# Attention of a streaming encoder: head pairs side by side in column tiles, probabilities stationary

**Trace summary.** One profiled execution on the slowest core, in us unless ns is written; L12 is line 12 of the kernel. 1 busy time (PEld: TensorE's weight loads), 2 busy tenths in 40 slices (PEclk: granted clock), 3 DMA queues, 4 the chain that ended last, 5 costly groups with the idle time before them and its releaser, 6 DMA issues.

```text
span 740.8 us, 6068 instructions; the slowest of 8 cores (734.8 to 740.8 us)
## 1 busy us (share of the span) xinstructions
PE 572.4 (77%) x2384; PEld 235.7 (32%) x2384; DVE 51.3 (7%) x122; ACT 45.0 (6%) x81; POOL 12.7 (2%) x25
## 2 busy tenths in 40 slices
PE   3999999999999999969666666566656566666664
PEld 2566663333336673323121222111211111111111
DVE  3321110000001201011000000000000000000001
ACT  1100001010012110110000010000000000000000
POOL 1000000000000101000000000000000000000000
PEclk9999999999999859998999999999999999999998
DMA  8999999999999968999999999999999999999981
GB/s 249 334 333 325 334 328 326 337 339 334 338 336 330 337 212 244 330 328 334 329 330 334 336 338 335 336 333 337 338 333 340 332 341 335 333 336 337 339 309 44
DMA packets 34714, 236.15 MB, mean 319 GB/s; under 512 B 4197, under 2 KB 5477, under 8 KB 6656
## 3 DMA queue, kind: packets, MB, share of 16 engines
q1 hardware_dynamic: 32224, 231.36, 93.5%
q10 hardware_dynamic: 1808, 2.13, 1.0%
q0 software_dynamic: 656, 2.29, 0.9%
HBM read 234.77 MB, written 0.99 MB: 318 GB/s over the span
## 4 chain that ended last, share of the span: by engine, by line
SPq 48%; PE 41%; DMA 7%; issue 2%; DVE 1%; ACT 0%; DVEq 0%; ACTq 0%
SPq L376 47%; PE ps L442 18%; PE ps L522 8%; PE ps L425 7%; DMA w_raw<-w_ff 4%; DMA w_raw<-w_k 3%; PE ps L527 1%; PE ps L648 1%; PE ps L636 1%; PE ps L656 1%; PE ps L671 1%; PE ps L649 1%; PE ps L536 1%; PE ps L546 1%; PE ps L457 0%
## 5 line engine op out<-in xcount | busy, mean ns | idle before, releaser
L442 PE MATMUL ps<-w_raw,z_t 128*64 128x512 f32 x432 | 106.1, 608 | 65.7 <-DMA w_raw<-w_ff 65.7
L442 PE MATMUL ps<-w_raw,h_n 128*64 128x512 f32 x440 | 105.4, 600 | 57.1 <-DMA w_raw<-w_ff 57.1
L442 PE MATMUL ps<-w_raw,ht 128*64 128x512 f32 x384 | 86.8, 597 | 0.0
L442 PEld LDWEIGHTS ps<-w_raw,z_t 128*64 128x64 f32 x432 | 31.1, 137 | 139.3 <-issue 139.3
L425 PE MATMUL ps<-ht,w_raw 128*128 128x272 f32 x256 | 63.0, 406 | 13.4 <-DMA w_raw<-w_k 13.4
L442 PEld LDWEIGHTS ps<-w_raw,h_n 128*64 128x64 f32 x440 | 31.3, 136 | 126.2 <-issue 126.2
L425 PEld LDWEIGHTS ps<-ht,w_raw 128*128 128x128 f32 x256 | 49.7, 196 | 25.8 <-issue 15.5
L522 PE MATMUL ps<-w_raw,ht 128*128 128x512 f32 x128 | 57.0, 598 | 0.0
L442 PEld LDWEIGHTS ps<-w_raw,ht 128*64 128x64 f32 x384 | 25.8, 136 | 53.4 <-issue 53.3
L522 PEld LDWEIGHTS ps<-w_raw,ht 128*128 128x128 f32 x128 | 23.7, 190 | 32.5 <-issue 32.5
L1104 DVE TENSOR_TENSOR normed<-ps,per_token 128x512 f32<-128x512 f32 x2 | 1.4, 692 | 387.2 <-ACT stage L853 387.2
(11 more groups left out here) (165 smaller groups left out, 234.5 us busy)
## 6 DMA issues: line engine op xcount, KB each, us to landing
w_raw<-w_ff SPq DMA_DIRECT2D x109, 1024.0 KB, 34.7
w_raw<-w_g SPq DMA_DIRECT2D x32, 1024.0 KB, 23.6
more_raw<-w_ff SPq DMA_DIRECT2D x19, 1024.0 KB, 34.0
w_raw<-w_out SPq DMA_DIRECT2D x13, 1024.0 KB, 16.6
w_raw<-w_k SPq DMA_DIRECT2D x8, 1024.0 KB, 32.3
w_raw<-w_q SPq DMA_DIRECT2D x8, 1024.0 KB, 33.5
w_raw<-w_v SPq DMA_DIRECT2D x8, 1024.0 KB, 21.3
w_raw<-w_u SPq DMA_DIRECT2D x8, 1024.0 KB, 22.4
```

The lines of the kernel that those rows point to most:

```text
L442: last = pe.matmul(out[c * BLK:(c + 1) * BLK, :], stationary(k), raw[:, cols], start=(k == 0), stop=(k == nk - 1))
```

**Old kernel.**

- time before, median of 3 runs: 767.9 us (741.38 to 771.74)
- time of the profiled execution: 742.71 us
- its span, slowest core: 740.8 us
- TensorE matmuls busy: 572.4 us, 77% of the span
- VectorE, ScalarE, GpSimd busy: 51.3, 45.0, 12.7 us
- moved by DMA: 236.15 MB, mean 319 GB/s
- mean granted TensorE clock: 0.966 to 0.974 of full, by core

**Reference program.**

```python
# one layer: D_MODEL 2048, 16 heads of 64, ATTN_W 1024, D_FF 8192, all float32
# prompt: 1 stream of 256 frames; sample: 8 streams of 16 new frames, each with 256 cached ones
def forgetting_attend(q, k, v, cq, ck, qpos, kpos):
    s = jnp.einsum('bqhd,bkhd->bhqk', q, k).astype(jnp.float32) * SCALE
    bias = jnp.transpose(cq, (0, 2, 1))[..., :, None] - jnp.transpose(ck, (0, 2, 1))[..., None, :]
    mask = kpos[None, :] <= qpos[:, None]
    s = jnp.where(mask, s + bias, -jnp.inf)
    p = jax.nn.softmax(s, axis=-1)
    return jnp.einsum('bhqk,bkhd->bqhd', p.astype(v.dtype), v)
...
h = rmsnorm(x, g_mix_pre)
q, k, v, logf, u, ga, gb = split_projection(h, w_in, b_f)     # one matrix, 2048 x 8208
a_out = fox_prompt(q, k, v, logf)                             # or fox_sample: cached + new keys
pooled = multi_scale_pool(u_hist, u, pos)                     # trailing means over 2, 4, 8, 16 frames, less the frame
br_a = a_out @ w_attn_up
br_b = grouped(pooled @ w_pool) * pool_scale
m = sigmoid(ga) * br_a + sigmoid(gb) * br_b
x = x + rmsnorm(m @ w_out, g_mix_post)
h = rmsnorm(x, g_ffn_pre)
x = x + rmsnorm(square(relu(h @ w_ff1)) @ w_ff2, g_ffn_post)
```

**Change tried.** Scores: the two head pairs of a prompt tile, or the four of a sample tile, are written to column tiles of their own (rows of 64 or 32 of the same bank) and no longer summed over zero-padded queries; the bias products come first. Values: the turned probabilities of a pair are the stationary side (64 or 32 columns) and the values move (128 columns), in column tiles side by side; the result has queries on the partitions. ScalarE copies it to SBUF, TensorE turns it in six transposes (jobs at_p and at_s, in banks 6 and 7), and ScalarE copies the blocks into a_t. The second natural-order product, the pooling product, one gate copy and the first pool product change their places in the order.

```diff
--- before.py
+++ after.py
@@ -124,9 +124,9 @@
     3: ["k3", "k7", "v1_t0", "s2", "s5", "pv_s", "up1", "norm1", "last1"],
     4: ["q", "u", "g3", "out0", "ff2_0"],
     5: ["g0", "g1", "g2", "out1", "ff2_1"],
-    6: ["ssq", "f_rows", "cum_p", "q_t", "s0", "s3", "pt_p0", "pt_s", "pooled", "scale0", "m_t0", "post0", "x2_t0",
+    6: ["ssq", "f_rows", "cum_p", "q_t", "s0", "s3", "pt_p0", "pt_s", "pooled", "scale0", "at_p", "m_t0", "post0", "x2_t0",
         "z_t0", "z_t2", "z_t4", "z_t6"],
-    7: ["rcol", "f", "cum_s", "s1", "s4", "pt_p1", "pt_n", "pv_p", "scale1", "m_t1", "post1", "x2_t1",
+    7: ["rcol", "f", "cum_s", "s1", "s4", "pt_p1", "pt_n", "pv_p", "scale1", "at_s", "m_t1", "post1", "x2_t1",
         "z_t1", "z_t3", "z_t5", "z_t7"],
 }
 JOB = {name: (b, n) for b, names in JOBS.items() for n, name in enumerate(names)}
@@ -242,12 +242,13 @@
     c_rows = place("c_rows_sb", [ROWS, C_ROWS.width], F32, PROB)
 
     Q = top[0]
-    q_p = place("q_p", [P, RT_P, 2, 2, 2, OWN])
-    q_s = place("q_s", [P, RT_S, 4, 4, 2, QS])
+    q_p = place("q_p", [P, RT_P, 2, 2, OWN])
+    q_s = place("q_s", [P, RT_S, 4, 2, QS])
     hist = place("hist_sb", [HIST, POOLW], F32, Q)
     m_tok = place("m_tok", [P, 2, HALF], F32, Q)
     m_n = place("m_n", [P, KD, BLK], F32, Q + 4 * KB)
 
+    top[0] = max(top[0], Q + 8 * KB)
     SG = top[0]
     sg = place("sg", [P, 4, HALF])
     br = place("br", [P, 2, HALF])
@@ -453,7 +454,7 @@
             def turn(job, source):
 
                 out = claim(job)
-                for b in range(4):
+                for b in range(source.shape[1] // P):
                     last = pe.transpose(out[:, b * P:(b + 1) * P], source[:, b * P:(b + 1) * P], ident)
                 last.then_inc(full(job), 1)
 
@@ -531,23 +532,23 @@
             def scores(tile):
                 out = claim(f"s{tile}")
                 if tile < RT_P:
-                    o = out[:, 0:SEQ]
+                    pe.matmul(out[:, 0:SEQ], head_sel(tile), negc_p[:, :], start=True, stop=False)
+                    pe.matmul(out[:, OTHERS:SEQ], c_small[:, C_SMALL["row_p"]], c_small[:, C_SMALL["tri_p"]],
+                              start=False, stop=False)
                     for b in range(2):
-                        pe.matmul(o, q_p[:, tile, b].rearrange("p b e t -> p (b e t)"), kt_p[:, 2 * tile + b, :],
-                                  start=(b == 0), stop=False)
-                    pe.matmul(o, head_sel(tile), negc_p[:, :], start=False, stop=False)
-                    last = pe.matmul(out[:, OTHERS:SEQ], c_small[:, C_SMALL["row_p"]], c_small[:, C_SMALL["tri_p"]],
-                                     start=False, stop=True)
+                        last = pe.matmul(out[b * 2 * OWN:(b + 1) * 2 * OWN, 0:SEQ],
+                                         q_p[:, tile, b].rearrange("p e t -> p (e t)"), kt_p[:, 2 * tile + b, :],
+                                         start=False, stop=True)
                 else:
-                    o = out[:, 0:SKEYS]
                     a = tile - RT_P
+                    pe.matmul(out[:, 0:SKEYS], head_sel(tile), negc_s[:, :], start=True, stop=False)
+                    pe.matmul(out[:, PAST:SKEYS], c_small[0:QS, C_SMALL["row_s"]],
+                              c_small[0:QS, C_SMALL["tri_s"]], start=False, stop=False)
                     pe.wait_ge(kc_landed, 16)
                     for b in range(4):
-                        pe.matmul(o, q_s[:, a, b].rearrange("p b e t -> p (b e t)"), kt_s[:, 4 * a + b, :],
-                                  start=(b == 0), stop=False)
-                    pe.matmul(o, head_sel(tile), negc_s[:, :], start=False, stop=False)
-                    last = pe.matmul(out[:, PAST:SKEYS], c_small[0:QS, C_SMALL["row_s"]],
-                                     c_small[0:QS, C_SMALL["tri_s"]], start=False, stop=True)
+                        last = pe.matmul(out[b * 2 * QS:(b + 1) * 2 * QS, 0:SKEYS],
+                                         q_s[:, a, b].rearrange("p e t -> p (e t)"), kt_s[:, 4 * a + b, :],
+                                         start=False, stop=True)
                 last.then_inc(full(f"s{tile}"), 1)
 
             def pooled():
@@ -621,32 +622,34 @@
             gates(29)
             turned_prompt(0)
             turned_prompt(1)
+            natural(1)
             gates(30)
-            natural(1)
             turned_stream()
+            pooled()
             gates(31)
-            pooled()
 
             out = claim("pv_p")
             for job in ("v0_t0", "v0_t1", "v1_t0", "v1_t1", "pt_p0", "pt_p1"):
                 wait_read(pe, job)
-            for pair in range(PAIRS):
-                tile, b = divmod(pair, 2)
+            for tile in range(RT_P):
                 for t in range(2):
-                    last = pe.matmul(out[:, pair * 2 * OWN:(pair + 1) * 2 * OWN], v_p[:, t, pair * P:(pair + 1) * P],
-                                     pt_p[:, tile, t, b * 2 * OWN:(b + 1) * 2 * OWN], start=(t == 0), stop=(t == 1))
+                    for b in range(2):
+                        rows, pair = slice(b * 2 * OWN, (b + 1) * 2 * OWN), 2 * tile + b
+                        last = pe.matmul(out[rows, tile * P:(tile + 1) * P], pt_p[:, tile, t, rows],
+                                         v_p[:, t, pair * P:(pair + 1) * P], start=(t == 0), stop=(t == 1))
             last.then_inc(full("pv_p"), 1)
             out = claim("pv_s")
             pe.wait_ge(vc_landed, 16)
             for job in ("v_nat0", "v_nat1", "pt_s", "pt_n"):
                 wait_read(pe, job)
-            for pair in range(PAIRS):
-                a, b = divmod(pair, 4)
-                o = out[:, pair * 2 * QS:(pair + 1) * 2 * QS]
-                cols, dims = slice(b * 2 * QS, (b + 1) * 2 * QS), slice(pair * P, (pair + 1) * P)
-                for t in range(2):
-                    pe.matmul(o, vc[:, t, dims], pt_s[:, a, t, cols], start=(t == 0), stop=False)
-                last = pe.matmul(o, v_s[:, dims], pt_n[:, a, cols], start=False, stop=True)
+            for a in range(RT_S):
+                for t in range(3):
+                    for b in range(4):
+                        rows, pair = slice(b * 2 * QS, (b + 1) * 2 * QS), 4 * a + b
+                        dims = slice(pair * P, (pair + 1) * P)
+                        old = t < 2
+                        last = pe.matmul(out[rows, a * P:(a + 1) * P], pt_s[:, a, t, rows] if old else pt_n[:, a, rows],
+                                         vc[:, t, dims] if old else v_s[:, dims], start=(t == 0), stop=(t == 2))
             last.then_inc(full("pv_s"), 1)
 
             def spread(job, name, half):
@@ -660,8 +663,7 @@
             for half in range(2):
                 spread(f"scale{half}", "pool_scale", half)
 
-            wait_read(pe, "pooled")
-            for half in range(2):
+            def pool(half):
                 job = f"pool{half}"
                 out = claim(job)
                 raw = weights(INDEX["pool", half])
@@ -672,11 +674,19 @@
                                          raw[:, cols], start=(kk == 0), stop=(kk == 1))
                 last.then_inc(full(job), 1)
 
+            wait_read(pe, "pooled")
+            pool(0)
+            wait_read(pe, "pv_p")
+            turn("at_p", stage[:, 0, :])
+            wait_read(pe, "pv_s")
+            turn("at_s", stage[:, 1, 0:2 * P])
+            pool(1)
+
             def attended(k):
                 return a_t[:, k, :]
 
-            wait_read(pe, "pv_p")
-            wait_read(pe, "pv_s")
+            wait_read(pe, "at_p")
+            wait_read(pe, "at_s")
             columns("up0", "up", 0, 0, 4, PAIRS, attended)
             columns("up1", "up", 4, 0, 2, PAIRS, attended)
             pe.wait_ge(m_ready, 1)
@@ -810,7 +820,6 @@
             gate(2)
             for tile in range(6):
                 softmax(tile)
-            gate(3)
             act.wait_ge(pads_zero, 1)
             wait_full(act, "pooled")
             nc.scalar.copy(p_t[:, :, 0:NT],
@@ -824,8 +833,12 @@
                     last = nc.scalar.copy(a_t[dims, :, t0:t0 + width], o[dims, :, e * width:(e + 1) * width])
                 last.then_inc(free(job), 1)
 
-            attended("pv_p", OWN, 0)
-            attended("pv_s", QS, OWN)
+            gate(3)
+            wait_full(act, "q_t")
+            wait_full(act, "pv_p")
+            nc.scalar.copy(stage[:, 0, :], bank("pv_p")).then_inc(free("pv_p"), 1)
+            wait_full(act, "pv_s")
+            nc.scalar.copy(stage[:, 1, 0:2 * P], bank("pv_s")[:, 0:2 * P]).then_inc(free("pv_s"), 1)
 
             def spread(job, half):
                 wait_full(act, job)
@@ -836,6 +849,8 @@
             act.wait_ge(u_stored, 32)
             for half in range(2):
                 spread(f"scale{half}", half)
+            attended("at_p", OWN, 0)
+            attended("at_s", QS, OWN)
 
             def turned_merged(half):
                 wait_full(act, f"m_t{half}")
@@ -1000,10 +1015,10 @@
```

(8 more changed lines are left out.)

**Forecast.** The weight stream was taken as the bound: 8 us saved on values and 5 on scores, less transposes and copies, nearly close its 10.4 us hole, taking 742.7 to about 732 us; range 727 to 760 us.

**After the run.** New time over old: 0.9845, so faster.

| | before | after |
|---|---|---|
| median of 4 runs | 756.97 us (741.38 to 771.74) | 731.38 us (728.83 to 734.03) |
| profiled execution | 742.71 us | 730.68 us |
| its span | 740.8 us | 728.6 us |
| TensorE matmuls busy | 572.4 us | 557.3 us |
| mean DMA rate over the span | 319 GB/s | 324 GB/s |

The ratio of the times, undisturbed runs against undisturbed runs, is 0.9845 (95% interval 0.982 to 0.9869): 1.55% faster. The two medians of the table can't be divided: in some executions of before, and in most of those on the two chips of the experiments, some cores ended some 25 us later, with a granted clock of 0.84 from 60 to 200 us where a trace was kept, so the ratio leaves such executions of before out.

What follows compares the result with a forecast made beforehand.

Steps and rivals of the forecast that it cites:

- The bound: Whole kernel: the weight stream bounds it almost everywhere, with DMA engines busy at 334 GB/s outside one hole.
- the ceiling: Attention stage, 268 to 284 us: only 10.4 us of idle stream can be won; further TensorE savings become waits for weights.
- The value products: Prompt and stream value products on TensorE: 19.8 us (about 18.5 end to end) fall to 11 us, 8 us saved.
- The scores and the additions: Attention on TensorE: scores save 5 us; six transposes add about 1 us, ScalarE copies out and back 1 to 2 us.
- How much earlier the first weight slots come free: After the attention stage: raw slots are freed 11 to 14 us earlier, against 10.4 us of hole.
- The 0.5 us of hole that the prediction left over: Weight stream at the attention stage: the hole nearly closes, with perhaps 0.5 us left.
- The way to a slower kernel: Attention: narrow tiles don't overlap, records cost as now, ScalarE round trip stands open; hole grows 4 us, to 746 us.
- The range: Whole kernel time: 727 to 760 us, the upper end set far away because earlier times spread from 741.4 to 771.7.
- the sum's own figure: Whole kernel: time falls from 742.7 to about 732 us, by 1.4%.

**Why the prediction was right about the hole and wrong about the value products.**

The main cause of the measured 1.55% (ratio 0.9845, 0.982 to 0.9869) is that a hole in the weight stream closed. The kernel before let its DMA engines stand still for 10.4 us (share 0.35 from 268 to 284 us), since TensorE worked through the attention while all raw slots were full. With the change the share is 1.00 there, and the profiled execution went from 742.71 to 730.68 us. When the value products of the changed kernel were done four times over, with nothing else changed, the hole rose from 1.0 us (two cores) to 9.8 us (median of six) and the median span of the cores at full clock from 714.9 to 723.6 us.

- **The bound: right; the ceiling: right, but read on one core.** The prediction took the stream as the bound and the hole of the slowest core, 10.4 us, as all that can be won. The time fell by 12.0 us, more than that. Over 240 to 290 us the holes of the eight cores before were 9.5 to 15.5 us, 12.0 us in the mean, and the mean span fell by 12.3 us, so the size fits when all cores are read. The forecast of 732 us met 731.38 us. That the hole is a cap is seen in the trace: TensorE gained 16 us, the stream had no more to give, and TensorE then waited at least 3.3 us for weights. The times don't show the cap by themselves: TensorE's 4.8 us in the scores were worth 3.4 us alone (95% interval 2.4 to 5.8) and 1.1 us on top of the side by side value products (-0.5 to 2.7).
- **The value products: the term was mis-sized.** The prediction priced 80 narrow records at 0.14 us each by the 64 column weight load, 11 us in all, and 8 us saved. They took 4.2 us, 14.1 us less than before. The step that failed is to price each record by its load as if the column tiles stood in line. It cost the forecast of the time nothing, since the saving forecast about filled the hole and the measured one more than filled it. With the tiles issued in series the 48 records of the stream took 7.1 us, 147 ns each, just that price; with the neighbours in different column tiles they took 1.85 us, 39 ns each. The prompt's took 60 to 75 ns each in either order. The Trainium skill, "TensorEngine Tiling (Array Packing)", Key Properties, says that tiles can load weights and multiply in parallel; the trace agrees for the four tiles of 32, with a factor of 3.8, while the two tiles of 64 show no difference by order. The clue was in the profile of before: the gate products, in two column tiles of 64, ran 16 records of 512 moving columns in 3.6 us, 0.22 us a record, where the value projection, with 128 stationary columns, took 0.44 us a record (16 in 7.1 us):

```profile
207.24 7.13 PE L522 MATMUL ps<-w_raw,ht 128*128 128x512 f32 x16
229.52 3.65 PE L442 MATMUL ps<-w_raw,ht 128*64 128x512 f32 x16
```

- **The scores and the additions: right.** 5 us were forecast for the scores, 4.8 us came: a prompt tile went from 1.83 to 1.35 us, a sample tile from 2.81 to 1.37 us. The transposes took 0.87 us, and the round trip over ScalarE left no wait on TensorE, since the two pool products stand around it.
- **How much earlier the first weight slots come free (the end of the pool products): too low, at no cost.** 11 to 14 us were forecast, and the pool products ended 16 us earlier. The forecast's own terms don't give its figure: 8 and 5 us saved, less 1 us and 1 to 2 us added, make 10 to 11 us, and 11 to 14 us would have closed a hole of 10.4 us with none left over. Measured, 14.1 and 4.8 us come from the products and 1.8 us from the spread of the pool scale, which took 1.98 us at a granted clock of 1.00 instead of 3.76 us at 0.50; the first pool product gained about 1 us in the same way. Against that, the slowest core after the change began the attention 1.5 us later than the slowest core before, TensorE waited 0.94 us for the copy of the turned probabilities, and the pooling and the last gate unit now fell into the stretch at half clock: the unit took 3.5 us where 1.9 us is usual. The 0.5 us of hole that the prediction left over are gone on that core (share 1.00); of the excess, 3.3 us show as waits for the weights of the out projection.
- **The way to a slower kernel didn't happen.** The prediction's way to 746 us had column tiles that don't overlap, each record at its old price, and the round trip over ScalarE standing openly on TensorE's path. With the stream's tiles in series, at 147 ns a record, the median span of four cores at full clock was 719.9 us, still far below the 733.3 us of before on that chip; the whole change was not timed there.
- **The range and what 732 us is a gain against.** 727 to 760 us held the time, but its upper half rested on the spread of the times before, not on the sum. All four runs came between 728.83 and 734.03 us. Against the median before that was given, 767.9 us, the forecast reads as a gain of 4.7%, which neither the sum nor the measurement supports; the sum's own figure, 1.4% from 742.7 us, is what met the measured 1.55%. So the size of the gain was missed by that choice of what to set 732 us against, and not by the mechanism.

**What to carry to other kernels.**

Look for holes in the stream that bounds a kernel, on every core and not on the slowest alone, and expect no more from a change there than their size: over the traced cores a microsecond of hole went with 0.99 us of span, and TensorE's gain beyond the hole showed up as waits for weights. Where small products have few moving columns, make the small side stationary in column tiles and let the long side move, and order the instructions so that neighbours are in different column tiles: for four tiles of 32 columns that order alone was worth 5.2 us of 7.1 us, for two tiles of 64 nothing. A later stage that waits on full buffers is moved by what comes ahead of the first buffer that is freed, so savings may be taken anywhere between the last unit used and that one.

**What was not expected of the hardware.**

The stretch at 1.2 GHz moved and shrank. The kernel before, on its slowest core:

```profile
244.00:254.00 10.00, 10.00 (x55) 5.31 (x53) 2.96 (x5) 1.97 (x2) 1.51 (x3) 1.00 0.99 339
254.00:278.00 24.00, 24.00 (x93) 19.52 (x94) 0.00 (x0) 2.90 (x7) 0.55 (x1) 0.53 0.70 239
```

The changed kernel:

```profile
249.00:256.00 7.00, 7.00 (x34) 4.18 (x35) 0.00 (x0) 1.50 (x2) 0.00 (x0) 0.52 0.99 346
256.00:266.00 10.00, 10.00 (x100) 4.67 (x98) 1.15 (x2) 4.34 (x10) 1.82 (x2) 1.00 1.00 321
```

In both, TensorE did transposes and pooling products of 48 and 96 moving columns before the clock fell. Before, it stayed low through all value products, 24 us, though TensorE was never idle, and rose again after the products of 512 columns had begun. Now it lasts 7 to 8 us, and from 256 us on the side by side products ran at full clock. A TensorE that was always busy by its records, with short products behind long weight loads (weight loads fill 19.5 of the 24 us), stood at half its clock; that the loads are the cause was not tried. The Trainium skill, "TensorE: Matmul & The Clock Gate", Loop structure matters more than you think, lays the clock to the loop nest: dense products keep it up, and a long DMA wait before each product lets it fall. The trace agrees in the first part (1.00 in the changed kernel from 268 to 284 us, through products of 512 columns) and has another kind of fall: in the kernel before, the granted clock fell to 0.53 with TensorE 100% busy and no wait in front of it.

With the tiles in series the clock fell a second time, behind the stream's products. On core 5:

```profile
264.00:267.00 3.00, 3.00 (x9) 0.74 (x8) 0.00 (x0) 0.59 (x1) 0.00 (x0) 0.54 0.82 239
```

The first pool product took 3.3 us there, where it took 1.94 us with the tiles side by side. So the issue order of the tiles cost more than the 5.2 us of the products themselves.
